# Gate and convolution blocks in pieces between the steps of the attention, and sums of squares in one block behind the large products

## The chip, the cores and the metric

The kernel runs on one core of a Trainium2 chip. The metric is the device time of one execution in microseconds (us). Three runs of the kernel before gave 1007.96, 1006.91 and 1000.61 us. The engines are named as the profile names them: PE (TensorE, with PEld for its weight loads), DVE (VectorE), ACT (ScalarE), POOL (GpSimd), SP (SyncE, which issues nearly all DMAs).

## The reference

Two layers of a decoder trunk, 256 tokens of width 1024, all in float32. Cut to what matters:

```python
for l in range(2):
    mod = silu(c) @ w_ada[l] + b_ada[l]                  # six vectors: shift1, scale1, gate1, shift2, scale2, gate2
    h = rms_norm(x, g_norm1[l]) * (1 + scale1) + shift1
    ca, cb, uq, uk, uv, uiq, uik, uiw, ug = split(h @ w_in[l])
    y_conv = silu(layer_norm(causal_conv31(ca * sigmoid(cb)) + conv_b)) @ w_conv_out[l] + b_conv_out[l]
    # index scores choose 64 keys for each query, then attention with 8 heads of 64 over these keys
    y_attn = dsa_attention(rope(rms_norm(uq)), rope(rms_norm(uk)), uv, rope(uiq), rope(uik), uiw) @ w_attn_out[l]
    g = sigmoid(ug)                                      # two gates of 1024 channels
    x = x + gate1 * ((g[0] * y_conv + g[1] * y_attn) @ w_out[l])
    h2 = rms_norm(x, g_norm2[l]) * (1 + scale2) + shift2
    x = x + gate2 * moe(h2)                              # 32 experts of width 256, two for each token
```

## The kernel before

Channels lie on the 128 partitions and tokens along the free dimension: xT and hT are 128 x 8 x 256. Every engine has its own program, written out by hand, which runs strictly in the order written; semaphores join the engines. `pe.wait_ge(...)` stops PE and all that stands behind it until another engine has counted that far.

Each layer has a mixer stage and an expert stage.

The mixer stage. The input projection is cut into eight blocks of 512 columns (KVI has 424): KVI, Q, CA, CB, G0 to G3. `run_block` (L522) computes one block in one go: each of the last six is four groups of eight products 128x128x256 (line L542), 64 matmul records in all, as each float32 product is two records. Blocks alternate between PSUM banks 0/1 and 2/3; ACT copies each block out (`keep_block`, L972), which frees its banks for the block after next. Between the blocks PE does the steps of the attention: turning the rotated queries and keys (`turn`, L487), index scores (L586), attention scores (L597), turning the probabilities, their products with the values (L667, L683). After every step it waits for ACT or DVE.

DVE does in this stage, in this order: the query and key norm and rotation, index sums and the choice of keys for the first and the second half of the tokens (`add_index`, `select`), masks, the convolution of 31 taps in three parts (`convolve`: L1378, L1381, L1422), with `normalise(0)` and `normalise(1)` between the second and third part (L1387, L1393; they wait for the products of probabilities and values), then one `ada_item` (a 1024x512 part of the modulation weights times silu(c), L1237 to L1241, seven steps of 0.76 us), then the centring for the layer norm (L1433). The last tap signals `conv_ready`, the centring `centred`; ACT squares (L1076) and signals `ln_sq_ready`.

Then PE runs the attention's output projection (L707, eight outputs n of four products each). Before n = 2 it waits for `conv_ready` and sums the convolution over the channels (L578); before n = 4 it waits for `ln_sq_ready` and sums the squares (L578). Then come the convolution's output projection (L717) and, as DVE delivers the merged branches in four parts with more `ada_item`s between them, the output projection (L733, eight outputs of eight products). Between its outputs PE runs `sum_squares` (L607: ones times two squared chunks of x, four records) and, before n = 4, `sum_modulation` (L478: 64 records of one column, which sum DVE's partial results over the partitions). For two of the modulation parts of the next layer PE does the whole item itself (`whole_ada_item`, L571) and ACT copies the result (`keep_ada`, L997). `keep_warm` (L484) runs products that nobody reads.

After the last square ACT takes the root, DVE the reciprocal, both scale hT; PE computes the router's logits (L478), turns hT (L487), DVE chooses the experts and sorts, PE ranks, and PE's `sort` (L787) gathers the tokens by expert: half 0 before the first expert, half 1 after it began. Every engine branches on a flag before that. `rests` (L1532, line L1537) is DVE's part that keeps the rounding remainder of the turned hT, `hn_rest`.

The expert stage. For each of 32 experts SP loads 3 MB of weights into a ring of five slots; the gate and up weights of expert e wait until expert e - 5 has used its own (`gate_up_used`), and the first experts are loaded during the mixer stage. PE does L807, L822 and turns. At its end PE puts the rows back (L913), with three of the four `sum_squares` of the next layer's first norm between the outputs c. At the start of layer 1 `keep_warm(18)` fills the time till hT is ready.

## Time and profile before

| what | value |
|---|---|
| median of three runs | 1006.91 us |
| lowest and highest | 1000.61 and 1007.96 us |
| the profiled execution | 1007.3 us, of which the span of the core 1005.5 us |
| PE busy | 912.9 us (91% of the span) |
| DVE busy | 471.0 us (47%) |
| ACT busy | 225.9 us (22%) |
| mean granted TensorE clock | 0.983 of full |
| chain that ended last | PE 64%, DVE 12%, DMA 10%, SP's queue 8%, ACT 3% |
| DMA | 305.89 MB, mean 304 GB/s |

The page shows the span in 40 slices of 25 us. PE is at eight tenths or more in nearly every slice, and DMA is at nine tenths or more in two long stretches, 300 to 500 us and 780 to 980 us: these are the expert stages. In the mixer stages between them PE and DVE are both busy, and DMA is idle for much of the time. A row of the timeline gives start, duration, engine, line, operation, out<-in with its shape, the count of records merged, and in brackets the idle time before it with what ended it.

### The profile page before, as it was taken

To read this page: it belongs to the slowest core of one execution; us is meant where nothing else is said; L and a number is where in the kernel's file an instruction comes from. 1 tells how busy PE (TensorE), PEld (TensorE's weight loads), DVE (VectorE), ACT (ScalarE), POOL (GpSimd) and SP (SyncE) were. 2 spreads that over 40 slices of the span, in tenths; PEclk is the share of its full clock that TensorE was granted. 3 is DMA by queue.
4 is the path that set the end of the run, shared out by engine and by line. 5 is a ranking of instruction groups with operands and counts; after the bars stand their busy time and mean duration, and the time that the engine had idled before them with its cause. 6 is when DMAs were issued, how large, how long until landed. Compare 5 with 4: busy or idle time off the path is not lost.

```text
span 1005.5 us, 14521 instructions
## 1 busy us (share of the span) xinstructions
PE 912.9 (91%) x5936; PEld 621.5 (62%) x5936; DVE 471.0 (47%) x1049; ACT 225.9 (22%) x433; POOL 9.9 (1%) x21
## 2 busy tenths in 40 slices
PE   4899999999689999988889999999978999998886
PEld 3457788877465555544474787887876555554445
DVE  0378799793641111111149779989264111111113
ACT  2102331301322222211241214321032222211123
POOL 1000100000000000000000001000000000000000
PEclk9999999998899999999999999999989999999999
DMA  9999522678959999999993953342964999999971
GB/s 276 398 408 404 184 84 84 214 270 353 376 187 381 422 426 423 423 426 422 417 352 130 349 192 120 139 161 91 376 253 164 378 422 424 425 422 426 424 303 43
DMA packets 85831, 305.89 MB, mean 304 GB/s; under 512 B 4240, under 2 KB 6912, under 8 KB 69376
## 3 DMA queue, kind: packets, MB, share of 16 engines
q1 hardware_dynamic: 85344, 304.44, 76.1%
q0 software_dynamic: 416, 0.46, 0.6%
q8 instruction: 50, 0.82, 0.3%
q14 instruction: 21, 0.17, 0.1%
HBM read 303.84 MB, written 1.05 MB: 303 GB/s over the span
## 4 chain that ended last, share of the span: by engine, by line
PE 64%; DVE 12%; DMA 10%; SPq 8%; ACT 3%; issue 2%; DVEq 0%; ACTq 0%
PE ps L542 16%; PE ps L807 15%; PE ps L822 8%; DMA space<-in_w_up 7%; PE ps L487 5%; PE ps L733 4%; DVE space L1239 4%; SPq L456 3%; PE ps L707 3%; SPq L458 3%; PE ps L536 3%; SPq L462 2%; DMA space<-in_w_ada 2%; PE ps L787 2%; PE ps L607 2%
## 5 line engine op out<-in xcount | busy, mean ns | idle before, releaser
L807 PE MATMUL ps<-space,hT 128*64 128x256 f32 x2048 | 235.0, 382 | 22.5 <-DMA space<-in_w_up 18.5
L807 PEld LDWEIGHTS ps<-space,hT 128*64 128x64 f32 x2048 | 142.5, 137 | 99.2 <-DMA space<-in_w_up 23.5
L542 PE MATMUL ps<-hT,space 128*128 128x256 f32 x768 | 170.9, 384 | 0.2 <-DMA space<-in_w_in 0.2
L542 PEld LDWEIGHTS ps<-hT,space 128*128 128x128 f32 x768 | 146.7, 192 | 24.2 <-issue 4.1
L487 PEld LDWEIGHTS ps<-const,space 128*128 128x128 f32 (+1 forms) x564 | 62.9, 146 | 101.7 <-issue 87.0
L822 PE MATMUL ps<-space,rstd 128*64 128x512 f32 x512 | 124.0, 605 | 0.0
L1616 DVE COPY space<-ps 128x256 f32<-128x256 f32 x64 | 27.2, 424 | 202.1 <-PE ps L807 202.1
L487 PE MATMUL ps<-const,space 128*128 128x128 f32 (+1 forms) x564 | 97.3, 295 | 23.0 <-DMA space<-in_conv_w 9.8
L1106 ACT COPY space<-ps 128x512 f32 x64 | 37.7, 589 | 290.1 <-PE ps L487 290.1
L1381 DVE SCALAR_TENSOR_TENSOR space<-space,taps 128x256 f32<-128x256 f32 x232 | 92.3, 480 | 0.0
L1239 DVE SCALAR_TENSOR_TENSOR space<-space,silu_c 128x512 f32<-128x512 f32 x108 | 81.2, 752 | 3.8
L1622 DVE TENSOR_TENSOR rstd<-ps,std 128x128 f32<-128x128 f32 x64 | 18.7, 291 | 128.8 <-ACT std L1112 128.8
L733 PE MATMUL ps<-space 128*128 128x256 f32 x256 | 60.1, 392 | 3.4 <-DVE space L1463 3.4
L822 PEld LDWEIGHTS ps<-space,rstd 128*64 128x64 f32 x512 | 31.1, 136 | 47.2 <-issue 47.0
L733 PEld LDWEIGHTS ps<-space 128*128 128x128 f32 x256 | 49.4, 196 | 12.6 <-DVE space L1463 5.8
L536 PE MATMUL ps<-space,hT 128*128 128x512 f32 (+1 forms) x128 | 52.4, 571 | 2.9 <-ACT hT L1017 1.7
L1115 ACT COPY space<-ps 128x512 f32<-128x512 f32 x64 | 37.5, 586 | 43.6 <-PE ps L822 43.6
L1613 DVE COPY hT<-space 128x512 f32 x64 | 27.3, 427 | 35.3 <-issue 20.0
L536 PEld LDWEIGHTS ps<-space,hT 128*128 128x128 f32 x128 | 24.8, 195 | 29.1 <-issue 27.5
L1004 ACT ACTIVATE hT<-xT 128x512 f32<-128x512 f32 x16 | 9.7, 627 | 106.8 <-DVE xT L1472 98.9
L707 PE MATMUL ps<-space 128*128 128x256 f32 x128 | 28.8, 381 | 2.3 <-ACT space L1071 2.3
L991 ACT ACTIVATE space<-ps 128x1024 f32<-128x1024 f32 x8 | 8.2, 1024 | 88.4 <-PE ps L542 88.4
(178 smaller groups left out, 762.2 us busy)
## 6 DMA issues: line engine op xcount, KB each, us to landing
space<-in_w_gate SPq DMA_DIRECT2D x64, 1024.0 KB, 16.8
space<-in_w_up SPq DMA_DIRECT2D x64, 1024.0 KB, 18.8
space<-in_w_down SPq DMA_DIRECT2D x64, 1024.0 KB, 16.3
space<-in_w_ada SPq DMA_DIRECT2D x24, 2048.0 KB, 14.4
space<-in_w_in SPq DMA_DIRECT2D x14, 2048.0 KB, 18.3
space<-in_w_out SPq DMA_DIRECT2D x4, 2048.0 KB, 7.7
space<-in_w_attn_out SPq DMA_DIRECT2D x2, 2048.0 KB, 8.5
space<-in_w_conv_out SPq DMA_DIRECT2D x2, 2048.0 KB, 8.1
```

The lines of the kernel that those rows point to most:

```text
L456: sp.dma_start(gate_up_of(slot)[:, 0].rearrange("p c n -> p (c n)"), src("w_gate", "(p c) n -> p (c n)", c=DC)).then_inc(gate_up_in[l][slo ...
L487: return nc.tensor.transpose(dst, src, ident[0:n_rows, 0:n_rows])
L536: last = mm(ps[:, bank + t, 0:n], hT[:, c, t * P:(t + 1) * P], wt[:, c, :], start=c == 0, stop=c == DC - 1)
L542: last = mm(ps[:, bank + n // 2, (n % 2) * T:(n % 2 + 1) * T], wt[:, c, n * P:(n + 1) * P], hT[:, c, :], start=c == 0, stop=c == DC - 1)
L707: last = mm(ps[:, n // 2, (n % 2) * T:(n % 2 + 1) * T], wt[:, c, n * P:(n + 1) * P], attnT[:, c, :], start=c == 0, stop=c == 3)
L733: last = mm(ps[:, n // 2, (n % 2) * T:(n % 2 + 1) * T], wt[:, c, (n % 4) * P:(n % 4 + 1) * P], merged[:, c, :], start=c == 0, stop=c == DC ...
L807: last = mm(ps[g * BLK:(g + 1) * BLK, 0, 0:FE], xe[:, buffer, c, :], gate_up_of(slot)[:, g, c, :], start=c == 0, stop=c == DC - 1)
L822: last = mm(ps[half * BLK:(half + 1) * BLK, 2, :], hid[:, f, :], wt[:, f, half * 512:(half + 1) * 512], start=f == 0, stop=f == FC - 1)
L1106: return nc.scalar.copy(made[:, :, bass.ds(at, BLK)].rearrange("p (h c) s -> p h c s", h=2), ps[:, 3, :].rearrange("p (c h s) -> p h c s", ...
L1115: return nc.scalar.copy(y_sb, ps[:, 2, :])
L1239: do(stt(out=acc, in0=wt[:, c, :], scalar=silu_c[:, c, 0:1], in1=acc, op0=ALU.mult, op1=ALU.add))
L1381: ins = stt(out=ca[:, c, :], in0=src, scalar=wt, in1=ca[:, c, :], op0=ALU.mult, op1=ALU.add)
```

## The change

Each of the six blocks from CA to G3 is computed in four pieces (`run_piece`) of eight products, 24 pieces in all, and the pieces are spread between the steps of the attention: five before the queries are turned, then 1, 2, 4, 1, 3, 4, 1, 1, 1 and 1, with the attention's steps between them. Their order among themselves stays. The wait for the last block's copy moves from before the attention's output projection to before its output n = 4, and ACT copies that block after the turned attention result rather than before it.

In the output projection three of the four quarters of `sum_modulation` go ahead of the first output, behind a new wait for `merged_ready`. The four `sum_squares` go behind the last output, in both norms. In layer 0 both whole modulation items come after all squares, ACT keeps both results after its root, and the sum of them, with DVE's `keep_modulation`, moves behind the turning of hT into another bank. `keep_warm` before the sort goes from 8 to 11 products, and in layer 1 the products between and behind the squares (10 and 8) become 18 behind them. In `sort` all products with `hn_rounded` come first, then all with `hn_rest`, so that only the second group waits for the last `rests`, and DVE does `rests((2, 3))` after the first half of the one-hot rows.

The diff, with most context lines left out:

```diff
@@ -519 +519 @@
+        piece = Place()
+        def run_piece():
+            j, n = at.block, piece.n
+            bank = 2 * (j % 2)
+            if n == 0:
+                pe.wait_ge(*s.block_kept.at(j - 1))
+                piece.item = item(DC)
+            for c in range(DC):
+                last = mm(ps[:, bank + n // 2, (n % 2) * T:(n % 2 + 1) * T],
+                          piece.item[:, c, n * P:(n + 1) * P], hT[:, c, :], start=c == 0, stop=c == DC - 1)
+            piece.n = (n + 1) % 4
+            if n == 3:
+                last.then_inc(s.item_used.sem, 1)
+                at.block += 1
+        def run_pieces(count):
+            for _ in range(count):
+                run_piece()
         def run_block():
...
             bank = 2 * (j % 2)
-            if j >= 2:
-                pe.wait_ge(*s.block_kept.at(j - 1))
-            if BLOCKS[j] in ("KVI", "Q"):
-                n = N_KVI if BLOCKS[j] == "KVI" else 512
-                wt = item(DC, DC * n)
-                for t in range(TC):
-                    for c in range(DC):
-                        if t == 0:
-                            wait_h(1, c)
-                        last = mm(ps[:, bank + t, 0:n], hT[:, c, t * P:(t + 1) * P], wt[:, c, :],
-                                  start=c == 0, stop=c == DC - 1)
-            else:
-                wt = item(DC)
-                for n in range(4):
-                    for c in range(DC):
-                        last = mm(ps[:, bank + n // 2, (n % 2) * T:(n % 2 + 1) * T],
-                                  wt[:, c, n * P:(n + 1) * P], hT[:, c, :], start=c == 0, stop=c == DC - 1)
+            n = N_KVI if BLOCKS[j] == "KVI" else 512
+            wt = item(DC, DC * n)
+            for t in range(TC):
+                for c in range(DC):
+                    if t == 0:
+                        wait_h(1, c)
+                    last = mm(ps[:, bank + t, 0:n], hT[:, c, t * P:(t + 1) * P], wt[:, c, :],
+                              start=c == 0, stop=c == DC - 1)
             last.then_inc(s.item_used.sem, 1)
-        def sum_modulation(bank, partial, ml, third, quarters=range(4)):
+        def sum_modulation(bank, partial, ml, third, quarters=range(4), column=0):
...
                 for i in range(4):
-                    n = 4 * quarter + i
+                    n = column + 4 * quarter + i
                     last = mm_halves(ps[:, bank, n:n + 1], partial[:, quarter, i * P:(i + 1) * P], ones[:, 0:1],
@@ -622 +635 @@
         run_block()
-        run_block()
+        run_pieces(5)
@@ -636 +649 @@
             last.then_inc(s.turn_done.sem, 1)
+        run_piece()
         pe.wait_ge(*s.turn_kept.at(4))
         index_unit(0)
-        run_block()
+        run_pieces(2)
         pe.wait_ge(*s.index_kept.at(1))
         index_unit(1)
-        run_block()
+        run_pieces(4)
         pe.wait_ge(*s.index_kept.at(2))
...
         attention_unit(0, 0)
+        run_piece()
         pe.wait_ge(*s.att_masked.at(1))
         attention_unit(1, 0)
-        run_block()
+        run_pieces(3)
         pe.wait_ge(*s.att_masked.at(2))
         attention_unit(1, 1)
-        run_block()
+        run_pieces(4)
@@ -659 +674 @@
             last.then_inc(s.prob_turned.sem, 1)
+        run_piece()
         pe.wait_ge(*s.prob_kept.at(2))
@@ -670 +686 @@
         for g in range(4):
+            if g == 2:
+                run_piece()
             if g >= 2:
@@ -683 +701 @@
         last.then_inc(s.pv_done.sem, 1)
-        run_block()
+        run_piece()
@@ -692 +710 @@
         last.then_inc(s.attn_turned.sem, 1)
+        run_piece()
         pe.wait_ge(*s.attn_kept.at(1))
-        pe.wait_ge(*s.block_kept.at(len(BLOCKS)))
         wt = item(4)
...
+            if n == 4:
+                pe.wait_ge(*s.block_kept.at(len(BLOCKS)))
             if n == 2:
@@ -722 +742 @@
         pe.wait_ge(*s.ya_used.at(4))
+        pe.wait_ge(*s.merged_ready.at(1))
+        sum_modulation(4, partial_late, l, 2, (0, 1, 2))
         for n in range(DC):
             if n == 4:
-                sum_modulation(4, partial_late, l, 2)
+                sum_modulation(4, partial_late, l, 2, (3,))
             if n % 4 == 0:
@@ -737 +759 @@
                 last.then_inc(s.out_done.sem, 1)
-            if n in (3, 5, 7):
-                sum_squares(s, 2, (n - 3) // 2)
+        for p in range(4):
+            sum_squares(s, 2, p)
         if l + 1 < DEPTH:
             whole_ada_item(PE_ADA[4])
-            sum_squares(s, 2, 3)
             whole_ada_item(PE_ADA[5])
-            sum_modulation(5, partial_next, l + 1, 0)
         else:
-            keep_warm(10)
-            sum_squares(s, 2, 3)
-            keep_warm(8)
+            keep_warm(18)
         pe.wait_ge(route_in[l], 16 * N_ROUTE)
@@ -763 +781 @@
+        if l + 1 < DEPTH:
+            sum_modulation(7, partial_next, l + 1, 0)
         hint = pe.mark_branch_hint_location()
@@ -772 +792 @@
             s.rank_done.sem, 1)
-        keep_warm(8)
+        keep_warm(11)
...
             slots = slice(half * T, (half + 1) * T)
-            pe.wait_ge(*s.hn_rest_ready.at(4))
+            pe.wait_ge(*s.hn_kept.at(4))
             pe.wait_ge(*s.onehot_ready.at(TC * (half + 1)))
...
                 pe.wait_ge(*s.sorted_kept.at(4))
-            for c in range(DC):
-                for part in (hn_rounded, hn_rest):
+            for part in (hn_rounded, hn_rest):
+                if part is hn_rest:
+                    pe.wait_ge(*s.hn_rest_ready.at(4))
+                for c in range(DC):
                     for t in range(TC):
                         last = mm(ps[:, 4 + c // 2, (c % 2) * T:(c % 2 + 1) * T], part[:, t, c, :],
-                                  sorter[:, t, slots], start=part is hn_rounded and t == 0,
-                                  stop=part is hn_rest and t == TC - 1)
-                if c % 2:
-                    last.then_inc(s.sorted_done.sem, 1)
+                                  sorter[:, t, slots], start=part is hn_rounded and t == 0 and c % 2 == 0,
+                                  stop=part is hn_rest and t == TC - 1 and c % 2 == 1)
+                    if part is hn_rest and c % 2:
+                        last.then_inc(s.sorted_done.sem, 1)
@@ -915 +937 @@
                 last.then_inc(s.final_done.sem, 1)
-            if l + 1 < DEPTH and c in (3, 5, 7):
-                sum_squares(sig[l + 1], 1, (c - 3) // 2)
         if l + 1 < DEPTH:
-            sum_squares(sig[l + 1], 1, 3)
+            for p in range(4):
+                sum_squares(sig[l + 1], 1, p)
@@ -1003 +1024 @@
                          ACT.Square).then_inc(s.sq_ready.sem, 1)
-            if l == 0 and n == 2:
-                keep_ada(4)
             act.wait_ge(*s.ssq_ready.at(n))
...
             if l == 0:
-                for nth in range(4) if n == 1 else (5,):
+                for nth in range(4) if n == 1 else (4, 5):
                     keep_ada(nth)
@@ -1066 +1085 @@
                            ps[:, 6 + g % 2, :].rearrange("p (h t) -> p h t", t=T)).then_inc(s.prob_kept.sem, 1)
-        keep_block()
         act.wait_ge(*s.attn_turned.at(1))
         nc.scalar.copy(attnT, ps[:, 6:8, :].rearrange("p b (n t) -> p (b n) t", t=T)).then_inc(s.attn_kept.sem, 1)
+        keep_block()
@@ -1241 +1260 @@
-        def keep_modulation(ml, third, bank, nth):
+        def keep_modulation(ml, third, bank, nth, column=0):
...
             a, b = 16 * third, 16 * third + 16
-            do(tt(mod[:, ml, a:b], ps[:, bank, 0:16], row(ml, "b_ada")[:, a:b], ALU.add))
+            do(tt(mod[:, ml, a:b], ps[:, bank, column:column + 16], row(ml, "b_ada")[:, a:b], ALU.add))
@@ -1493 +1512 @@
         gain_and_shift(2, SHIFT2)
-        if l + 1 < DEPTH:
-            keep_modulation(l + 1, 0, 5, summed + 3)
         dve.wait_ge(*s.logits_done.at(1))
@@ -1545 +1562 @@
         ts(flag[0:1, l:l + 1], best[0:1, 0:1], float(BLK), None, ALU.is_gt).then_inc(s.flag_ready.sem, 1)
-        rests((2, 3))
+        if l + 1 < DEPTH:
+            keep_modulation(l + 1, 0, 7, summed + 3)
         do(tt(start, start, count_sb, ALU.subtract))
@@ -1567 +1585 @@
         onehots(0)
+        rests((2, 3))
         for b in range(NBLK):
```

## Rows read from the trace of the kernel before

**Rows 1.** Windows: us, busy of PE, PEld, DVE, ACT, POOL; PEclk, DMA share, GB/s.

```profile
278.00:282.00 4.00, 2.03 (x19) 1.81 (x19) 0.55 (x2) 1.61 (x3) 0.00 (x0) 1.00 0.00 0
...
310.00:400.00 90.00, 90.00 (x646) 46.38 (x644) 16.00 (x42) 18.97 (x42) 0.00 (x0) 1.00 1.02 424
...
758.00:762.00 4.00, 2.04 (x19) 1.61 (x19) 1.70 (x5) 0.82 (x2) 0.00 (x0) 1.00 0.00 0
```

**Rows 2.** Timeline of SP's DMA queue, layer 0: issue of expert 5's gate weights.

```profile
285.40 0.33 SPq L456 DMA_DIRECT2D space<-in_w_gate  x1
```

**Rows 3.** Timeline of PE, attention steps of layer 0 and its output projection's start.

```profile
83.06 1.96 PE L487 MATMUL ps<-const,space 128*128 128x128 f32 x16 [0.90 <-DVE space L1325]
85.83 0.73 PE L586 MATMUL ps<-space 32*128 32x128 f32 x16 [0.81 <-ACT space L1030]
...
120.11 1.71 PE L597 MATMUL ps<-space 64*128 64x256 f32 x8 [1.41 <-DVE space L1364]
121.75 15.15 PE L542 MATMUL ps<-hT,space 128*128 128x256 f32 x64
...
137.90 14.08 PE L542 MATMUL ps<-hT,space 128*128 128x256 f32 x64
...
154.06 2.05 PE L667 MATMUL ps<-space 128*128 128x128 f32 x16 [1.21 <-ACT space L1062]
...
159.10 3.84 PE L683 MATMUL ps<-space 128*128 128x128 f32 x32 [0.68 <-ACT space L1067]
...
178.77 3.72 PE L707 MATMUL ps<-space 128*128 128x256 f32 x16 [1.14 <-ACT space L1071]
...
187.50 1.89 PE L578 MATMUL ps<-space,const 128*128 128x256 f32 x8
```

**Rows 4.** Timeline of DVE, layer 0: normalise(1) and the last tap.

```profile
162.97 0.20 DVE L1387 RECIPROCAL space<-space 128x8 f32<-128x8 f32 x1 [0.86 <-PE ps L683]
...
176.55 1.66 DVE L1422 SCALAR_TENSOR_TENSOR space<-space,taps 128x256 f32<-128x256 f32 x4
```

**Rows 5.** Timeline of ACT, layer 0: squares for the layer norm.

```profile
185.51 1.06 ACT L1076 ACTIVATE space<-space 128x1024 f32<-128x1024 f32 x1 [5.50 <-DVE space L1433]
```

**Rows 6.** Timeline of PE, output projection of layer 0, from its merged input on.

```profile
214.95 11.49 PE L733 MATMUL ps<-space 128*128 128x256 f32 x52 [0.39 <-DVE space L1463]
228.22 1.13 PE L607 MATMUL ps<-hT,const 128*128 128x256 f32 x4 [1.77 <-ACT hT L1004]
229.28 3.21 PE L478 MATMUL ps<-const,space 128*64 128x1 f32 x64
232.41 9.22 PE L733 MATMUL ps<-space 128*128 128x256 f32 x32
...
252.05 1.13 PE L607 MATMUL ps<-hT,const 128*128 128x256 f32 x4
```

**Rows 7.** Windows, same columns as rows 1, layer 0's output projection.

```profile
230.00:236.00 6.00, 6.00 (x57) 5.27 (x56) 4.30 (x9) 0.63 (x1) 0.00 (x0) 0.50 1.05 427
```

**Rows 8.** Timeline of PE, layer 1: modulation sum and keep_warm(10).

```profile
715.18 2.03 PE L478 MATMUL ps<-const,space 128*64 128x1 f32 x64
...
732.79 2.40 PE L484 MATMUL ps<-const 128*128 128x128 f32 x20
```

**Rows 9.** Timeline of ACT, layer 0: keep_ada(5) and hT of the second norm.

```profile
255.10 0.58 ACT L997 COPY space<-ps 128x512 f32<-128x512 f32 x1 [1.41 <-PE ps L571]
256.37 2.08 ACT L1017 ACTIVATE hT<-hT,mod,gain 128x256 f32<-128x256 f32 x4 [0.68 <-DVE hT L1258]
```

**Rows 10.** Timeline of DVE, layer 0: rests((2, 3)).

```profile
266.83 1.27 DVE L1537 TENSOR_TENSOR hn_rest<-ps,hn_rounded 128x512 fp32r<-128x512 f32 x2
```

**Rows 11.** Timeline of PE, layer 0: the first sort's first products.

```profile
274.17 0.77 PE L787 MATMUL ps<-sorter,hn_rounded 128*128 128x256 f32 x2 [6.25 <-issue]
```

**Rows 12.** Timeline of PE, layer 1: the first sort's first products.

```profile
754.51 0.48 PE L787 MATMUL ps<-sorter,hn_rounded 128*128 128x256 f32 x2 [1.70 <-DVE sorter L1566]
```

**Rows 13.** Timeline of PE, end of layer 0: the last sum of squares.

```profile
524.66 1.13 PE L607 MATMUL ps<-hT,const 128*128 128x256 f32 x4 [0.77 <-ACT hT L1004]
```

## The prediction

> **What bounds the kernel now.** I read the page first: PE holds most of the chain that ended last, but DMA and SP's queue hold a share of it too. The windows show where. During the experts DMA moves 424 GB/s without a pause, and just before them it stands at 0 GB/s in both layers [rows 1]: the weights for the first five experts have arrived, and the next load waits until expert 0 has used its slot [rows 2]. So an expert stage ends one DMA stream after it began, and a microsecond won before its start is a microsecond won at its end, as long as the pause is not used up. The pause in layer 0 is some 8 us, as the second half of the preload is itself released by PE's whole modulation items and moves with them. Second, the timelines of PE and DVE through the mixer stage. PE pays small waits between the steps of the attention [rows 3], while DVE goes without a pause from its masks through the convolution and one modulation item to the centring, except for 0.86 us in which it waits for PE's products [rows 4]. The reader should see two chains here, nearly equally long. Third, the windows' granted clock: half rate in 230 to 236 us, after a wait and a run of one-column products [rows 6, 7].
>
> **The change part by part.**
>
> *Pieces between the attention's steps.* A block of four pieces takes 14.08 us at full clock, a piece 3.5 us [rows 3]. Up to the end of G2 the pieces cover PE's waits of 0.90, 0.81 and 1.41 us in layer 0, and the scores and the block behind the last wait ran slowly (1.71 us for eight records where the wait is absent about 1.1, and 15.15 for 14.08): 3.1 + 0.6 + 1.1 = 4.8 us in all [rows 3]. Then two pieces of G3 stand ahead of the last values' product, 7.0 us, and cover its waits of 1.21 and (with a short one of 0.3 between) 0.68 us only in part: I take 1.5. This product thus ends 7.0 - 4.8 - 1.5 = 0.7 us later than the 162.9 us at which it ends now, and DVE, which waited for it already, moves by the same 0.7 [rows 3, 4]. In layer 1 the first wait is nearly absent, so there it is 1.3 us. Behind it two pieces, the attention's turn and no wait remain: PE reaches the output projection at 163.7 + 7.0 + 1.0 = 171.7 rather than 178.8 us, 7 us earlier [rows 3].
>
> Where does this go? Before n = 2 PE needs the last tap: 178.2 us now, 178.9 then, so PE, through two outputs at 175.2, waits 3.7 us. Before n = 4 it needs ACT's squares, behind DVE's modulation item and the centring: 185.51 + 1.06 = 186.6 us now, 187.3 then; PE's mean and two outputs end at 184.3, and it waits 3.0 us more [rows 4, 5]. It goes on at 187.4 against 187.5 now [rows 3]. All the 7 us are given back in two waits for DVE. Layer 0 comes out at -0.1, layer 1 (1.3 instead of 0.7) at +0.4: together +0.3 us, and this is the part where the change seems to do most. The convolution's 120 steps and the item are not touched.
>
> The unknown is the clock. If the slow stretch behind the first scores stays, the product ends 1.7 us later and everything with it; if the clock falls after the new waits, the later outputs lose about what the slow block lost here, 1.1, to what 9.22 us for 32 records lost against 7.04, 2.2 [rows 3, 6]. The bounds for both layers together are 0 and 2 x (1.7 + 2.2) = 7.8 us. I take 0.5, near the low end, since the waits of 1 to 2 us in the later attention steps left no slow block behind them (14.08 us) [rows 3], and a slow stretch between the two new waits is hidden by the second.
>
> Here a rule of the Trainium skill bears on the rows. In "TensorE: Matmul & The Clock Gate", "What's actually happening", the clock gate follows how busy PE has been, and a throttled clock is the default that activity releases. The half clock of rows 7 behind a wait agrees. By that rule alone both new waits would cost, and the sum would stand nearer to the 7.8 us than to 0.5.
>
> *Output projection, layer 0.* From the last merged part PE takes 11.49 us to 226.4; then 1.77 us of wait for the first square, the sum of squares, 3.21 us of modulation at half clock and 9.22 us for 32 records [rows 6, 7]. Afterwards only one quarter of the modulation stays (2.03 / 4 = 0.5 us [rows 8]) and four outputs at full clock, 14.08 us [rows 3]: end of the last output at 226.4 + 0.5 + 14.1 = 241.0. The three quarters ahead (1.5 us) lie in the time in which PE waits for merged parts anyway, until 214.95; without this cover they would cost 1.5. DVE's update and ACT's square of the last part (0.9 + 0.6) are ready before PE is through the first three sums, so four sums in a row take 0.9 to 1.13 each, 3.6 to 4.5 us: the squares end at 244.7 to 245.5 instead of 253.2 [rows 6]. Say -8.4 us.
>
> *Both modulation items behind the squares.* ACT must now copy the second item before it scales hT. Two items of 1.92 us (the second lies between 253.18 and 255.10 us) and a copy of 0.58 end at 244.8 + 3.8 + 0.6 = 249.2, and hT starts there instead of 256.37: of the 8.4 us, 7.2 remain [rows 6, 9]. DVE's own four chunks are ready at that time. Logits, turn and choice follow at this distance; the moved modulation sum (2.0 to 3.2 us, [rows 6, 8]) lies under DVE's choice of experts. The flag comes 7.0 us earlier.
>
> *Sort, layer 0.* The first products come 6.25 us behind PE's last work and are released by issue, not by DVE, although rests((2, 3)) had held DVE 1.27 us [rows 10, 11]. So moving the rests gains nothing here, and three more products of keep_warm (0.8 us) may push the branch: I take -6.5. The new order signals the four parts of the sorted rows at the end rather than evenly, so ACT's copies of 0.6 us queue: +0.35. First expert: -6.1 us.
>
> *End of layer 0.* The last sum waited 0.77 us for ACT [rows 13]; three sums in front of it cover that. -0.8.
>
> *Output projection, layer 1.* There was no wait and no slow clock. Three quarters of the modulation leave the path (-1.5), and keep_warm(10) between squares goes from before to behind the last sum (-2.4, of which 0.2 to 0.4 was a wait for the square that returns) [rows 8]: -3.5. In the sort, DVE's rests were on the path, since DVE releases PE here [rows 12]: -1.2; PE's longer keep_warm and branch may take 0.4 back, the order 0.35. Layer 1: -3.5 - 1.2 + 0.4 + 0.35 = -3.95.
>
> Sum: 0.3 + 0.5 - 6.1 - 0.8 - 3.95 = -10.05, where layer 0's -0.1 counts in the first term. PE's logits and ranking in layer 1 may also run at full clock once the wait before them goes; 0 to 0.8 us, I take 0.4. This gives -10.5 us: the profiled execution would go from 1007.3 to 996.8. That execution is 0.4 us above the median of the runs shown, so the median goes to 996.4 us.
>
> **The rivals.**
>
> *The pieces reach the end* (chance 0.05). If DVE were not the later chain, PE's 7 us per layer would come on top. For: PE is the busiest engine. Against: DVE's continuous chain above. The time would be 996.4 - 12 = 984 us.
>
> *The clock takes a part back* (0.25). Both new waits per layer let it fall, or the slow stretch at the first scores stays: 3 to 6 us of the 7.8. For: half clock after a wait of 1.77 us [rows 7]. Against: later waits without it. Time about 1001 us.
>
> *The expert stages don't pass the gain on* (0.1). Layer 0's branch waits for its code behind the preload on the DMA queue, and the preload moves less than the flag, or the pause is used up. For: 6.25 us of issue in layer 0, under a busy queue, and 1.70 in layer 1 under an idle one [rows 11, 12]. Against: 0 GB/s in both layers [rows 1]. It would cost some 3 to 5 us: 1000 us.
>
> *PE's order makes it slower* (0.05). The pieces of G3 stand ahead of the values' product and PE can't run anything past them. If half clock sets in at the turns before them, two pieces take 14 us instead of 7, and DVE's normalise, the rest of the convolution, the item and everything behind move by 7 us more in each layer: 996.4 + 14 = 1010 us. It decides against the change from about 5 us of such delay per layer. For: the steps around the pieces are short and wait for ACT. Against: 2.05 us for 16 records and 3.84 for 32 in that stretch, both full rate [rows 3]. The Trainium skill ("TensorE: Matmul & The Clock Gate", "Step-by-step: what each phase is for") says that only weight loads are pulled ahead and products stay in program order; this case's rows, where PE keeps its program's order, agree.
>
> **How the numbers follow.** The forecast has 0.55, with its own range 993 to 999 us. The rivals reach from 984 to 1010. Leaving out the two ends of 0.05 each and a little more of runs that scatter (the runs before lie 7 us apart), the range is 990 to 1003 us. A measurement of this kernel can tell about 1% from no change, 10 us, and the forecast lies just on that edge: half of its share and the first rival, with some scatter, are faster by over 1%: 0.5. Within 1%: 0.46, the rest of the forecast and two rivals. Slower by over 1%: 0.04, from the last.
>
> **What would show it.** Right: PE waits of 3 to 4 us for DVE's last tap and about 3 us for ACT's squares in front of outputs 2 and 4 of the attention's output projection; the last values' product ends 0.7 to 1.3 us later; no gap between outputs 3 and 4 of the output projection in layer 0 and full clock there; hT scaled 1.2 us later than DVE would allow; 6 us of issue before layer 0's sort; the first expert about 6 us earlier in layer 0 and 10 to 11 in layer 1; expert stages as long as before. Wrong: half clock behind the new waits, a first expert in layer 1 less than 7 us earlier, or a pause of DMA before the experts that is gone.

## The result: 1.4 to 1.6% faster, more than forecast

| | before | changed |
|---|---|---|
| median of the runs | 1003.76 us (4 runs) | 991.41 us (4 runs) |
| lowest and highest | 999.26 and 1007.96 us | 988.92 and 993.50 us |
| ratio, 95% interval | | 0.986 [0.9827, 0.9894] |
| the profiled execution | 1007.3 us, span 1005.5 | 988.92 us, span 987.1 |
| PE busy | 912.9 us | 909.5 us |

Two of the many runs of the kernel before, at 1011.0 and 1011.1 us, count as slow and are left out of its spread below. Repeated runs of both kernels (medians 1005.90 and 990.07 us) gave 0.9843 [0.9783, 0.9902]. I had forecast 996.4 us, 10.5 us less than before; the change takes off 12 to 16 us. The direction held, and the median lies in the range of 990 to 1003 us, near its lower end; the profiled execution, at 988.92 us, lies below it. The size was forecast 2 to 5 us too small. The forecast's ratio, 0.9896, lies just outside the first interval and inside the second.

The timeline of PE in the changed kernel, layer 0, from the second scores to the output projection (answers to [rows 3, 6]):

```profile
115.77 3.72 PE L532 MATMUL ps<-hT,space 128*128 128x256 f32 x16
119.42 1.13 PE L610 MATMUL ps<-space 64*128 64x256 f32 x8
...
158.22 3.84 PE L701 MATMUL ps<-space 128*128 128x128 f32 x32 [0.73 <-ACT space L1086]
...
169.69 3.62 PE L727 MATMUL ps<-space 128*128 128x256 f32 x16
177.40 3.78 PE L591 MATMUL ps<-space,const 128*128 128x256 f32 x8 [4.09 <-DVE space L1441]
180.97 4.23 PE L727 MATMUL ps<-space 128*128 128x256 f32 x16
185.62 1.97 PE L591 MATMUL ps<-space,const 128*128 128x256 f32 x8 [0.41 <-ACT space L1095]
...
213.14 11.49 PE L755 MATMUL ps<-space 128*128 128x256 f32 x52 [0.39 <-DVE space L1482]
224.56 0.63 PE L478 MATMUL ps<-const,space 128*64 128x1 f32 x16
225.12 14.08 PE L755 MATMUL ps<-space 128*128 128x256 f32 x64
239.04 3.62 PE L620 MATMUL ps<-hT,const 128*128 128x256 f32 x16
```

The wait of 1.41 us before the second scores has gone, and eight records take 1.13 us, not 1.71. PE reaches the output projection of the attention at 169.69 rather than 178.77 us, then waits 4.09 us for the last tap. Its sum of squares over the convolution starts at 185.62, against 187.50 before. What remains of the 9 us is 1.9, of which 0.9 lies before the first convolution block, in code that was not changed. The clock fell in the wait: the eight records behind it take 3.78 us, where 1.89 is full speed. At the output projection's end nothing stands between its records: 14.08 us for the last four outputs, where 1.77 us of wait, 3.21 of modulation and 9.22 for two outputs had stood.

The windows of the changed kernel (columns as in rows 1) show the fall, and DMA before and during the experts:

```profile
176.00:182.00 6.00, 4.61 (x11) 3.67 (x12) 5.79 (x11) 0.00 (x0) 0.00 (x0) 0.50 0.15 58
...
270.00:272.00 2.00, 2.00 (x16) 1.31 (x14) 1.83 (x7) 0.00 (x0) 0.00 (x0) 0.76 0.01 4
300.00:400.00 100.00, 100.00 (x714) 51.12 (x711) 18.00 (x47) 21.35 (x47) 0.00 (x0) 1.00 1.02 424
```

The granted clock is 0.50 from 176 to 182 us, from the second half of the new wait on. DMA still stands still before the experts (4 GB/s) and then streams 424 GB/s, as before.

The timelines of DVE and of SP's queue, layer 0:

```profile
162.10 0.20 DVE L1406 RECIPROCAL space<-space 128x8 f32<-128x8 f32 x1 [1.26 <-PE ps L701]
...
175.68 1.66 DVE L1441 SCALAR_TENSOR_TENSOR space<-space,taps 128x256 f32<-128x256 f32 x4
```

```profile
272.91 0.33 SPq L456 DMA_DIRECT2D space<-in_w_gate  x1
```

The values' product ends at 162.06, and DVE waits 1.26 us for it, not 0.86 [rows 4]. Expert 5's gate weights are issued at 272.91 instead of 285.40 us [rows 2].

The ranking and the sort, PE in layer 0:

```profile
255.32 0.78 PE L478 MATMUL ps<-space,const 128*64 128x32 f32 x20 [0.80 <-DVE space L1547]
256.03 2.72 PE L484 MATMUL ps<-const 128*128 128x128 f32 x22
261.45 2.15 PE L809 MATMUL ps<-sorter,hn_rounded 128*128 128x256 f32 x16 [2.70 <-issue]
263.44 2.08 PE L809 MATMUL ps<-sorter,hn_rest 128*128 128x256 f32 x16
267.54 5.34 PE L829 MATMUL ps<-space,hT 128*64 128x256 f32 x32 [2.02 <-DVE hT L1632]
```

and in layer 1:

```profile
652.19 2.78 PE L591 MATMUL ps<-space,const 128*128 128x256 f32 x8 [4.09 <-DVE space L1441]
...
660.41 1.97 PE L591 MATMUL ps<-space,const 128*128 128x256 f32 x8 [1.09 <-ACT space L1095]
...
729.38 1.28 PE L478 MATMUL ps<-space,const 128*64 128x32 f32 x20 [3.16 <-DVE space L1547]
730.59 4.89 PE L484 MATMUL ps<-const 128*128 128x128 f32 x22
735.24 2.16 PE L809 MATMUL ps<-sorter,hn_rounded 128*128 128x256 f32 x16
```

PE waits 2.70 us with issue before layer 0's sort, not 6.25 [rows 11], and the sort runs at full clock: 2.15 us for 16 records, where two took 0.77. The half clock has not gone, though. It now comes behind the sort: the first expert's 32 records take 5.34 us, where 3.67 is full speed. The first trace of the kernel before had 3.67, its two others 5.36. In layer 1, 22 records of keep_warm run at half clock (4.89 us) and end where the sort begins; before, DVE's one-hot rows released it [rows 12].

ACT, layer 0, answers to [rows 9]:

```profile
246.29 0.59 ACT L1018 COPY space<-ps 128x512 f32<-128x512 f32 x1 [1.13 <-PE ps L584]
246.77 2.07 ACT L1036 ACTIVATE hT<-hT,mod,gain 128x256 f32<-128x256 f32 x4
```

There is no wait between the kept item and hT: ACT scales as soon as it has kept the item.

To add this up, I took the distances between the same places of PE in the traces. Three traces of the kernel before (spans 1005.5, 1006.9 and 1001.2 us) and two of the changed one (987.1 and 988.2 us), in us:

| stretch on PE | before, three traces | changed, two | change of the mean | forecast |
|---|---|---|---|---|
| start to block CA, layer 0 | 68.1, 68.1, 68.0 | 67.2, 66.7 | -1.1 | 0 |
| CA to sum of the convolution's squares, layer 0 | 119.4, 120.4, 119.3 | 118.4, 120.1 | -0.5 | -0.1 |
| same, layer 1 | 118.7, 117.1, 119.6 | 118.3, 118.3 | -0.1 | +0.4 |
| from there to the last sum of squares, layer 0 | 65.7, 65.7, 62.5 | 57.0, 57.0 | -7.6 | -8.4 |
| same, layer 1 | 60.6, 60.6, 60.6 | 57.1, 57.0 | -3.6 | -3.5 |
| to the ranking, layer 0 | 12.0, 12.8, 12.1 | 12.7, 12.7 | +0.4 | +1.2 |
| same, layer 1 | 12.4, 12.7, 12.4 | 11.9, 11.9 | -0.6 | -0.4 |
| ranking to sort, layer 0 | 9.0, 6.9, 6.1 | 6.1, 6.1 | -1.2 | +0.7 |
| sort to first expert, layer 0 | 7.5, 8.4, 8.5 | 6.1, 6.1 | -2.0 | +0.35 |
| ranking to first expert, layer 1 | 12.0, 13.2, 12.0 | 11.9, 11.9 | -0.5 | -0.45 |
| first expert's down product to block KVI of layer 1 | 240.4, 240.2, 240.1 | 239.3, 239.4 | -0.9 | -0.8 |
| all else | | | +0.7 | 0 |

The changes add up to -17 us, within rounding the difference of the spans' means (1004.5 and 987.65). "All else" is mostly the time from the first expert's first product to its first down product: 9.45 to 10.07 us before and 10.04 to 10.08 in the changed kernel, which is 0.2 us more in layer 0 and 0.6 in layer 1, as the half clock now falls there. So of the 2.0 us that the sort gained in layer 0, 1.8 are left, and of the 0.5 us in layer 1 nothing. The forecast gave some terms as a whole and not by stretch: its 7.2 us up to the ranking and its 6.5 us up to the sort in layer 0 make +0.7 for the stretch between the two. The 0.5 us that the forecast added for new clock falls is not in the table.

### The profile page after: what moved, and what is told of

It reads as the page before. It is cut to its first block, busy times and chain, and to the rows that moved or that the text cites. A ratio compares the mean times of both kernels' runs of the same rounds, so it can differ in the third digit from the quotient of the medians.

```text
span 987.1 us, 14549 instructions
## 1 busy us (share of the span) xinstructions
PE 909.5 (92%) x5948; PEld 620.6 (63%) x5948; DVE 471.4 (48%) x1049; ACT 225.1 (23%) x433; POOL 10.0 (1%) x21
## 4 chain that ended last, share of the span: by engine, by line
PE 66%; SPq 11%; DVE 10%; DMA 7%; ACT 2%; issue 2%; DVEq 0%; ACTq 0%
PE ps L829 17%; PE ps L532 16%; PE ps L844 8%; PE ps L487 6%; PE ps L755 5%; DMA space<-in_w_up 5%; SPq L456 4%; SPq L458 3%; DVE space L1258 3%; PE ps L555 3%; DVE space L1400 3%; SPq L462 2%; DMA space<-in_w_in 2%; PE ps L620 2%; PE ps L935 1%
## 5 line engine op out<-in xcount | busy, mean ns | idle before, releaser
L829 PE MATMUL ps<-space,hT 128*64 128x256 f32 x2048 | 238.4, 386 | 22.4 <-DMA space<-in_w_up 18.4
L532 PEld LDWEIGHTS ps<-hT,space 128*128 128x128 f32 x768 | 144.2, 190 | 23.9 <-issue 2.5
L487 PEld LDWEIGHTS ps<-const,space 128*128 128x128 f32 (+1 forms) x564 | 64.9, 149 | 96.3 <-issue 86.9
L755 PEld LDWEIGHTS ps<-space 128*128 128x128 f32 x256 | 48.0, 190 | 8.4 <-DVE space L1482 2.2
L727 PEld LDWEIGHTS ps<-space 128*128 128x128 f32 x128 | 25.7, 201 | 4.0
```

What stands on the lines that cost most here:

```text
L487: return nc.tensor.transpose(dst, src, ident[0:n_rows, 0:n_rows])
L532: last = mm(ps[:, bank + n // 2, (n % 2) * T:(n % 2 + 1) * T], piece.item[:, c, n * P:(n + 1) * P], hT[:, c, :], start=c == 0, stop=c == D ...
L727: last = mm(ps[:, n // 2, (n % 2) * T:(n % 2 + 1) * T], wt[:, c, n * P:(n + 1) * P], attnT[:, c, :], start=c == 0, stop=c == 3)
L755: last = mm(ps[:, n // 2, (n % 2) * T:(n % 2 + 1) * T], wt[:, c, (n % 4) * P:(n % 4 + 1) * P], merged[:, c, :], start=c == 0, stop=c == DC ...
L829: last = mm(ps[g * BLK:(g + 1) * BLK, 0, 0:FE], xe[:, buffer, c, :], gate_up_of(slot)[:, g, c, :], start=c == 0, stop=c == DC - 1)
```

## The experiments

Nearly every number of one trace could be luck, so the first runs ask for the scatter and for the change's two halves. Three dots in a cut stand for lines left out.

**The kernel before again.** No edit.

> The kernel before, once more, for a second trace. Theory A (the extra gain over the forecast is scatter between executions): PE's wait with issue ahead of layer 0's first sort, 6.25 us in the first trace, is another length here, and the start up to the first convolution block (68.1 us) differs by up to 1 us; span 997 to 1005 us. Theory B (the extra gain is the change's): the wait is again 6 us or more.

1005.88 us (995.59 to 1010.0, 10 runs). Theory A holds for the length of the wait: 6.90 us from ranking to sort, not 9.0, and 4.14 us of issue, not 6.25. Not for the start: 68.05 us again.

**The changed kernel again.** No edit.

> The changed kernel, once more. Theory A: PE's issue wait ahead of layer 0's first sort, 2.70 us in the first trace, varies between some 2.5 and 6 us, and the span with it (987 to 992 us). Theory B: it stays near 2.7 us, because the branch now meets another state of the queue.

990.07 us (987.04 to 991.15). Ranking to sort took 6.08 us, as in its first trace, so these two runs stand for theory B; all traces together decide below.

**The pieces alone.** The kernel before with the diff's `run_piece` parts.

```diff
                 run_block()
-                run_block()
+                run_pieces(5)
...
                 attention_unit(0, 0)
+                run_piece()
                 pe.wait_ge(*s.att_masked.at(1))
...
-                pe.wait_ge(*s.block_kept.at(len(BLOCKS)))
```

> The kernel before with the pieces alone (their places, the later wait for the last block's copy, the copy behind the turned result); sums of squares, modulation sums, sort as before. Theory 1 (DVE's convolution and item are the later chain): 0 to 2 us faster than before, PE waits about 4 us for the last tap and 0.5 to 3 us for the squares in each layer. Rival (the pieces reach the end): 5 us or more faster.

1002.59 us, ratio 0.9985 [0.9952, 1.0018]: no difference that can be told. PE waits 4.09 us for the last tap and 1.09 for the squares in each layer. The rival, 5 us or more, is out: even the interval's lower end is 4.8 us.

**All but the pieces.** The changed kernel with `run_pieces(4)` at the six old places of the blocks, and the last block's wait and copy in their old places.

```diff
-                run_pieces(5)
+                run_pieces(4)
...
                 last.then_inc(s.pv_done.sem, 1)
-                run_piece()
+                run_pieces(4)
```

> The changed kernel with the pieces put back into whole blocks, all else as changed. Theory 1: 10 to 13 us faster than before, at most 2 us slower than the changed kernel. Rival: 5 us or more slower than the changed kernel.

996.09 us, 0.9899 [0.985, 0.9949]: 10 us faster than before, as theory 1 said, but 5 to 6 us behind the changed kernel, which is more than its 2 us and is what the rival gave; the intervals overlap. Two of its six runs lay at 988.6 and 989.0, the others at 995.8 to 997.9, and the trace is of a low one.

**DVE's item behind the centring.**

```diff
-                ada_item(partial_late)
                 dve.wait_ge(*s.mean_ready.at(1))
...
                     op0=ALU.mult, op1=ALU.add).then_inc(s.centred.sem, 1)
+                ada_item(partial_late)
```

> The changed kernel, with DVE's modulation item between the last tap and the centring put behind the centring, in both layers. Theory 1 (DVE's chain is the later one in the attention part): the squares come some 6 us earlier, PE's sum of them starts 2.5 to 4.5 us earlier, the last merged part some 2.5 us earlier in each layer, 4 to 6 us faster than the changed kernel (about 985 us). Rival (the item only moves into another wait of the same chain): within 1 us of the changed kernel.

986.46 us, 0.9802 [0.9767, 0.9837], about 4 us below the changed kernel, but the intervals touch and the trace (985.5) is only 1.6 us shorter. The step I had named hardly moved: CA to the squares' sum 119.5 us in layer 0 and 117.9 in layer 1. PE of this kernel, layer 0:

```profile
178.42 3.78 PE L591 MATMUL ps<-space,const 128*128 128x256 f32 x8 [4.09 <-DVE space L1441]
182.00 4.23 PE L727 MATMUL ps<-space 128*128 128x256 f32 x16
186.06 1.89 PE L591 MATMUL ps<-space,const 128*128 128x256 f32 x8
```

There is no wait before 186.06: PE itself is late, since the clock fell in the wait for the tap. With the item gone from the path, the slow products take its place. The 4 us of the medians are thus not explained by this step.

**The wait for the tap filled.** 14 idle products of the turned identity, nothing else.

```diff
                     if n == 2:
+                        fill(6, 14)
                         pe.wait_ge(*s.conv_ready.at(1))
```

> The changed kernel with 14 idle 128-column products ahead of the wait for the last tap, nothing else. Theory D (the new 4.1 us wait makes the clock fall, and the slow products behind it take the place of the wait for the squares): no half clock at 175 and 653 us, PE's sum of the squares waits for ACT again, 2 to 3 us; 0 to 2 us faster than the changed kernel, since DVE's item is then the later one. Rival (the fall costs nothing or the fill delays PE): same or slower.

997.02 us, 0.9923 [0.9899, 0.9947]: slower than the changed kernel by 6 to 7 us. Theory D's time is wrong; the rival's "same or slower" holds, but not for its reason. PE, layer 0:

```profile
176.79 1.99 PE L596 MATMUL ps<-space,const 128*128 128x256 f32 x8 [0.97 <-DVE space L1447]
178.62 3.62 PE L733 MATMUL ps<-space 128*128 128x256 f32 x16
185.02 3.36 PE L596 MATMUL ps<-space,const 128*128 128x256 f32 x8 [2.78 <-ACT space L1101]
...
265.41 2.99 PE L815 MATMUL ps<-sorter,hn_rounded 128*128 128x256 f32 x16 [4.32 <-issue]
```

The first fall is gone (1.99 us), and PE waits 2.78 us for the squares, as theory D said. But now the clock falls in that second wait (3.36 us for eight records), and this stretch hides behind nothing: from the squares' sum to the last sum of squares it takes 58.4 and 58.7 us rather than 57.0. That is 3 us in the two layers together; another 3.2 us is the way to layer 0's sort, with 4.32 us of issue in this trace. How often the runs without a trace had the second part is not known.

**The wait filled and the item moved.** Both edits above.

> The changed kernel with the same fill and with DVE's modulation item behind the centring. Theory D: now neither the clock nor the item holds the squares; their sum starts about 3 us earlier and the last merged part 2 to 3 us earlier in each layer; 4 to 6 us faster than the changed kernel (about 985 us). Rival: like the item alone, within 2 us.

984.55 us, 0.9803 [0.9759, 0.9847], though its trace again has the long way to the sort (9.30 us). PE, layer 0:

```profile
176.68 1.99 PE L596 MATMUL ps<-space,const 128*128 128x256 f32 x8 [0.97 <-DVE space L1447]
178.51 3.62 PE L733 MATMUL ps<-space 128*128 128x256 f32 x16
181.96 1.89 PE L596 MATMUL ps<-space,const 128*128 128x256 f32 x8
```

No wait and no slow record is left at the squares; CA to the squares' sum is 115.5 and 115.4 us, 3 us less in each layer. Two things each held this place: at it, the fill alone (118.4 us in both layers) and the item alone (119.5 and 117.9) gained nothing that can be told from the changed kernel's 118.3 to 120.1. The medians say less. 984.55 us is 5.5 us below the changed kernel, as theory D said, but also within 2 us of the item alone, as the rival said.

**All moves.** In addition ACT keeps the two whole items behind hT, and layer 1 has idle products behind the turning.

```diff
-ADA_BANKS = (0, 1, 0, 1, 4, 6)
+ADA_BANKS = (0, 1, 0, 1, 0, 1)
...
                 last.then_inc(s.logits_done.sem, 1)
+                if l == 0:
+                    pe.wait_ge(*s.pe_ada_kept.at(6))
...
                     sum_modulation(7, partial_next, l + 1, 0)
+                else:
+                    fill(7, 10)
```

> As the kernel with fill and item, and also: ACT keeps layer 0's two whole modulation items behind the scaling of hT (in banks 0 and 1, PE waits for them before it turns hT), and in layer 1 ten idle products behind the turning of hT. Theory: hT scaled 0.4 to 1 us earlier in layer 0, no half clock before layer 1's sort and the sort 1 us earlier; 1 to 2 us faster than with fill and item. Rival: PE's new wait in layer 0 gives it back.

983.66 us, 0.9787 [0.9746, 0.9828], the lowest median of all, though not to be told from the 984.55 us of the edit ahead of it. In layer 0 the squares' end to the ranking takes 11.9 instead of 12.7 us: the 0.7 is what ACT's kept items cost. In layer 1 ranking to sort is 4.6 instead of 5.9 us, the same as with fill and item alone, so the ten idle products brought nothing that shows.

**The sort as before.** The changed kernel with the old order of the sort, rests and `keep_warm(8)`.

```diff
-                keep_warm(11)
+                keep_warm(8)
...
+                rests((2, 3))
                 do(tt(start, start, count_sb, ALU.subtract))
```

> The changed kernel with the sort as before: products by output chunk, DVE's rests((2, 3)) ahead of the one-hot rows, keep_warm(8). Theory 1: in layer 0 the first products of the sort come at the same distance from the ranking (PE's branch sets it), in layer 1 within 0.5 us, as what the rests cost was about what the longer keep_warm costs; within 1.5 us of the changed kernel. Rival (the new order of the sort gave the surplus): 3 us or more slower than the changed kernel.

991.47 us, 0.9847 [0.9814, 0.9881]: the same as the changed kernel, so the sort gave no 3 us. Its trace, of its slowest run (995.33 us), has 9.24 us to the sort and then 8.50 us to the first expert, most of it at half clock. The three parts of this edit (order, rests, keep_warm) were not tried one by one.

**Idle products in the kernel before.**

```diff
                 attention_unit(0, 0)
+                fill(6)
...
+                    if l == 0 and n == 3:
+                        fill(8)
                     if n in (3, 5, 7):
                         sum_squares(s, 2, (n - 3) // 2)
```

> The kernel before with idle products put into two of its waits and nothing else changed: six 128-column products behind the first attention scores of each layer, eight ahead of the first sum of squares of layer 0's output projection. Theory C (much of the gain is clock that no longer falls): no half clock behind these two places, 3 to 6 us faster than before although PE does more. Rival (the order of the work alone counts): same time or slower.

1002.08 us, 0.996 [0.9935, 0.9985]: faster with more work on PE, in the low half of what theory C said. In its trace no half clock stands behind layer 0's first scores, a single short one stands in its output projection at 228 us, and one in layer 1 at 600 us.

**Whole blocks with idle products at the scores.** `fill(7, 6)` in the same place, in the kernel without pieces.

> The changed kernel with whole blocks, and six idle products behind the first attention scores of each layer. Theory C (what the pieces bring is that the clock no longer falls at the scores): no half clock there, 990 to 992 us, as the changed kernel. Rival (the pieces bring covered waits): it stays at 995 to 997 us, as with whole blocks alone.

993.7 us (987.24 to 995.19), 0.9866 [0.9821, 0.9912]: between both theories. In its trace the clock fell at 116.6 and 597.9 us all the same, in layer 0 before the first idle product: these six products don't prevent it. For the theories it is inconclusive.

**The one piece between the scores put behind them.**

```diff
                 attention_unit(0, 0)
-                run_piece()
                 pe.wait_ge(*s.att_masked.at(1))
                 attention_unit(1, 0)
-                run_pieces(3)
+                run_pieces(4)
```

> The changed kernel with the one piece between the attention's first and second scores put behind the second. Theory C (the uncovered wait of 1.4 us there makes the clock fall, and the convolution behind it starts later): half clock at 117 and 593 us in at least one layer, and DVE's masks 0 to 2 us earlier or later; 0 to 3 us slower than the changed kernel (990 to 994 us). Rival (the piece's place matters for nothing): within 1 us.

995.17 us (990.19 to 999.06), 0.9894 [0.9847, 0.9941], 4 to 5 us slower than the changed kernel, though the intervals overlap. PE in layer 0, and its windows:

```profile
115.67 2.08 PE L610 MATMUL ps<-space 64*128 64x256 f32 x8 [1.40 <-DVE space L1382]
117.67 15.71 PE L532 MATMUL ps<-hT,space 128*128 128x256 f32 x64
```

```profile
114.00:121.00 7.00, 5.60 (x22) 3.95 (x19) 5.89 (x9) 4.08 (x17) 2.87 (x4) 0.51 0.87 272
```

There is half clock for 6.8 us in both layers: the wait of 1.40 us is back, eight records take 2.08 us and a block 15.71. CA to the squares' sum is 122.4 and 122.5 us, 2 to 4 us more than in the changed kernel, of which 1.4 is the wait. This piece is worth its place.

But theory C's cause, the wait, does not fit. The clock falls at 114.2 us, as the wait begins, and the second trace of the changed kernel has a fall at 115.1 us where there is no wait at all:

```profile
114.15 1.28 PE L610 MATMUL ps<-space 64*128 64x128 f32 x16
115.36 5.24 PE L532 MATMUL ps<-hT,space 128*128 128x256 f32 x16
```

```profile
115.00:118.00 3.00, 3.00 (x12) 2.32 (x11) 2.71 (x4) 0.00 (x0) 2.26 (x3) 0.51 1.00 400
```

Common to all the falls here is what PE does before them: the one-column sums of the modulation and scores of 64 rows. Counted over the two layers of all 18 traces, the clock fell at this place in 11 of 14 stretches with the wait open, in 3 of 4 with six idle products in it, and in 2 of 18 with a piece in it. So the piece mostly keeps the clock up, idle products of this number don't, and why is open.

**Whole blocks again, a second trace.**

> The changed kernel with whole blocks, a second trace. Its runs lay at 988.6 and 989.0 or at 995.8 to 997.9 us; the first trace was of a low one. If this one is high: theory C says half clock at the scores in both layers (3.4 us long or more each, some 1.6 us lost in each), theory E says 9 us from ranking to sort; both together would make 6 us.

997.12 us, one of the high times. Both causes are there: CA to the squares' sum took 120.6 instead of 117.7 us in layer 0 (half clock from 117.8 us on, 6.8 us long), and ranking to sort 9.27 instead of 6.35. PE:

```profile
258.79 3.86 PE L484 MATMUL ps<-const 128*128 128x128 f32 x22
266.92 3.75 PE L802 MATMUL ps<-sorter,hn_rounded 128*128 128x256 f32 x16 [4.28 <-issue]
```

Together 5.8 us, and the sort ran slow too (2.0), of the 8.5 us between the two traces. One trace of each group can't show it for the others, but this would account for the two groups of times. It also says that of the 5 to 6 us between whole blocks and pieces only a part is the pieces': CA to the squares' sum, both layers added, took 237.5 and 240.2 us with whole blocks and 236.8 and 238.4 with pieces. Most of the rest lies at the branch and the sort, where the pieces have no part.

**Loads held, in the changed kernel and in the one before.** Experts 2 to 4 of layer 0 are loaded only once the sort has begun, so the queue is empty at the branch.

```diff
+                    if l == 0 and e == 2:
+                        sp.wait_ge(*s.sorted_done.at(1))
                     sp.dma_start(gate_up_of(slot)[:, 0].rearrange("p c n -> p (c n)"),
```

> The changed kernel, with SP's loads of experts 2 to 4 in layer 0 held until the sort has begun, so that the DMA queue is empty when the engines branch. Theory (the code behind the branch waits in the busy DMA engines): PE's issue wait ahead of layer 0's sort falls from 2.7 us to under 1.7 us as in layer 1. Rival: it stays, being the branch's own time. The end may come later, as the stream starts later.

> The kernel before, with the loads of experts 2 to 4 in layer 0 held until the sort has begun. Theory (a busy DMA queue can make the branch of layer 0 later): 6 us or less from ranking to sort, as in layer 1, where the queue is empty. Rival: 9 us happens here too. The time as a whole may be later by the stream's later start.

996.25 us and 1007.98 us. Ranking to sort took 6.23 and 5.78 us. In the first 1.22 us of it are issue, in the second DVE releases the sort by the profile:

```profile
256.23 4.21 PE L486 MATMUL ps<-const 128*128 128x128 f32 x22
261.66 2.15 PE L811 MATMUL ps<-sorter,hn_rounded 128*128 128x256 f32 x16 [1.22 <-issue]
```

```profile
267.72 0.76 PE L789 MATMUL ps<-sorter,hn_rounded 128*128 128x256 f32 x2 [3.02 <-DVE sorter L1568]
```

In the changed kernel the stretch from the first down product to layer 1 grew from 239.3 to 248.3 us: the stream of weights, started later, ends later by 9 us. This is the price that ties the experts' end to the stream's start.

**The kernel before, a third trace.**

> The kernel before, a third trace. Theory E (layer 0's way from the ranking to the sort takes one of two lengths, about 6 or about 9 us, whatever the kernel): one of these again, 9.0 and 6.9 us in the first two traces. Rival: another cause, any other length.

1003.05 us; 6.08 us from ranking to sort, and DVE's one-hot rows release it:

```profile
261.82 0.78 PE L478 MATMUL ps<-space,const 128*64 128x32 f32 x20 [1.70 <-DVE space L1530]
262.53 3.19 PE L484 MATMUL ps<-const 128*128 128x128 f32 x16
267.90 0.77 PE L787 MATMUL ps<-sorter,hn_rounded 128*128 128x256 f32 x2 [2.19 <-DVE sorter L1566]
```

Theory E holds with an exception, the 6.90 us. With a busy queue (414 to 422 GB/s between ranking and sort), 7 of 16 traces of layer 0 had 8.6 to 9.3 us, the rest 6.0 to 6.9; the two traces with held loads (3 and 6 GB/s) had 6.2 and 5.8, and layer 1, where the loads end within 2 us of the ranking, 4.6 to 6.1 us in all 18. A late branch was thus seen only with a busy queue, but this is weak: if the queue had no part, two traces would both be short in about one case of three ((9/16) squared), and layer 1 differs in more than its queue.

The traces say more on the code. They hold transfers of 16 KB each on a queue that the profile calls "q8 instruction". In 17 of the 18 traces of layer 0 the sort's first product starts 1.57 to 1.72 us after such a transfer has landed (0.98 us in the kernel before with held loads). That transfer starts 6.1 to 6.8 us behind the ranking in the 7 late traces and 3.4 to 4.3 us behind it in the other 11, the two with held loads among these (3.7 and 3.9). So the late sort goes with a late load of code. What makes that load late, the busy queue or another thing, was not shown.

## Why the prediction was right in direction and short in size

*The bound and the stream: right.* DMA still pauses before each expert stage, and the time from the first down product to the next layer or the end changed by less than 1 us, so what was won before it stayed won. The held loads show the reverse, 9 us.

*Pieces between the attention's steps: right in the main.* In the first traces PE reached the output projection 9.1 us earlier (0.9 of it from the start) and gave it back in two waits for DVE, 4.09 us for the tap where I had 3.7, and 0.41 for the squares where I had 3.0, since the clock fell in between and PE was slow instead. The pieces alone gave 0.15%, within its uncertainty. The values' product was to end 0.7 us later and ended at the same distance from CA (94.86 against 94.83 us): I counted 1.5 us of covered waits near it where it was 2.1. The sum over both layers was forecast at +0.3 and is -0.6.

*The unknown clock: the fall came, and cost close to nothing.* I took 0.5 us because later waits had left no slow block behind them. That reason failed: the clock fell in the new wait in both layers, in every trace that has the 4.09 us, and my list had this as a sign of being wrong. The rule of the Trainium skill ("TensorE: Matmul & The Clock Gate", "What's actually happening"), that the clock follows how busy PE has been, agrees with the fall. Its price is right for the other reason that I gave: the fall lay ahead of a second wait and was hidden. filled_tap_wait shows that with the fall moved one wait further, where nothing hides it, it costs 1.4 us in layer 0 and 1.7 in layer 1.

*Output projections, sums of squares: right.* -7.6 and -3.6 us against -8.4 and -3.5. The term for layer 0 was worked from a trace with 6.8 us of half clock there; another trace of before, without it, had 62.5 rather than 65.7 us in this stretch, so the change is worth 5.4 to 8.7 us there, depending on the clock.

*ACT's kept items: over-sized.* I charged 1.2 us; the whole stretch grew by 0.4 and moving the copies gave 0.7 back.

*The step that failed: the sort in layer 0.* I wrote that the first products come 6.25 us behind PE's last work, released by issue, that moving the rests gains nothing here, and took -6.5 and then +0.35 for the order: -6.1 us up to the first expert. The step took a wait that nothing in the program explains, read in one execution, for a fixed cost, and put the sort's clock at nothing. The runs showed in its place:

- The wait varies. From ranking to sort the three traces of before took 9.0, 6.9 and 6.1 us, and the changed kernel 6.1 us twice. The 1.2 us of gain in the table is most likely luck of these few traces: the late branch was seen in kernels of both kinds, and six of nine traces of edited versions of the changed kernel, all with a busy queue, have 8.6 us or more.
- The sort's clock. With the new order, rests and keep_warm the way from sort to first expert was 6.1 us in both traces, where before took 7.5 to 8.5. In all traces without the late branch it was 6.1 us with the new sort (six traces) and 7.4 to 8.7 with the old (five). Which of the three parts does it was not separated; the three more products of keep_warm, which I had priced only as a delay, are one candidate. The new order itself cost nothing that shows, where I had charged 0.35 in each layer: in layer 1 the sort at full clock took 6.0 us before and 6.1 after.

Against the forecast these two stretches came out 1.9 us (-1.2 for +0.7) and 2.3 us (-2.0 for +0.35) better. Together this is 4.2 us, two thirds of the 6.4 that the forecast lacked by the traces, less the 0.2 that the first expert gave back. The first expert came 12 us earlier in layer 0 and 17.5 us in layer 1 in the mean of the traces, where I had about 6 and 10 to 11. The medians don't confirm it: with the old sort the time was 991.47 us, the same as the changed kernel. So what the new sort brings over all executions stays open.

*The start: not foreseen.* CA begins 1.1 us earlier in code that is the same. Four traces of the kernel before and with its loads held had 67.9 to 68.1 us, fourteen of other kernels 65.6 to 67.2. The two groups don't overlap, so it is hardly scatter; the cause is not settled.

*The scatter.* The kernel before ran in 994.6 to 1010.1 us, the changed one in 987.0 to 993.5. The lowest times lie 7.5 us apart and the highest 16.6, so the forecast of 10.5 us is between. The change takes away two places where the clock fell in most traces of the kernel before (the scores, layer 0's output projection). That this takes off the slow runs most is likely but not shown.

*The chances.* The terms that I named for "faster by over 1%" are half of 0.55 and 0.05, which is 0.33 and not 0.5, and the rest of the forecast and two rivals are 0.63 and not 0.46. The result is faster by 1.4%.

## What to carry to other kernels

Before you fill a wait or move work out of a chain, ask what is second at that place: here the item and the slow clock each held the same product, and only both edits together gave 3 us a layer at that place. Price a filler by what it does to the clock of the work behind it, not by its own length, and ask whether that work is hidden. Look one step further than the stretch that got faster: here the half clock moved from the sort to the first expert. And read a wait that nothing in the program explains in more than one trace before it goes into a sum.

## What the runs showed of the hardware

- At the first attention scores, behind one-column sums and scores of 64 rows, the granted clock fell in 11 of 14 stretches with a wait of 1.40 us, in 3 of 4 with six idle products in the wait, and in 2 of 18 with a piece of eight products (3.6 us) in it. One of the falls began as the wait began, and both falls with a piece came where PE had not waited. Half clock lasted up to 6.8 us there, with 2.08 us for eight records and 15.71 for a block.
- The clock fell in all 14 stretches with a wait of 4.09 us for the last tap. With 14 idle products in that wait, which left 0.97 us of it, it did not fall there in any of six stretches.
- From ranking to sort layer 0 took 8.6 to 9.3 us rather than some 6 in 7 of 16 traces with 3 MB loads in the DMA queue, and in neither of two with an empty one. In 17 of 18 traces the first product behind the branch started 1.57 to 1.72 us after a 16 KB load of instructions had landed, early or late.
